# Value and gate chunk of three attention bodies as a seven-product pair, token sums made earlier, bodies unrolled

**Profile.** One profiled execution on the slowest core, in us unless ns is written; L12 is line 12 of the kernel. 1 busy time (PEld: TensorE's weight loads), 2 busy tenths in 40 slices (PEclk: granted clock), 3 DMA queues, 4 the chain that ended last, 5 costly groups with the idle time before them and its releaser, 6 DMA issues.

```text
span 1156.4 us, 14201 instructions
## 1 busy us (share of the span) xinstructions
PE 1149.4 (99%) x5253; PEld 955.8 (83%) x5253; DVE 842.6 (73%) x1064; ACT 580.8 (50%) x715; POOL 44.4 (4%) x37
## 2 busy tenths in 40 slices
PE   8999999999999999999999999999999999999998
PEld 7788888888888888888888888888888888888887
DVE  6686588576567567567566666789769858988997
ACT  6565545445445545535444454545535544554643
POOL 1110000000010000000000000000000000000000
PEclk9999999999999999999999999999999999999999
DMA  9998789658577587677678786755865685485872
GB/s 335 316 287 297 259 269 330 216 189 288 194 237 268 196 272 250 214 256 234 244 240 264 246 262 204 229 171 174 291 209 182 238 262 166 162 291 182 271 243 104
DMA packets 147944, 276.00 MB, mean 239 GB/s; under 512 B 9709, under 2 KB 32933, under 8 KB 147888
## 3 DMA queue, kind: packets, MB, share of 16 engines
q1 hardware_dynamic: 135808, 258.31, 66.5%
q10 hardware_dynamic: 11600, 16.87, 4.9%
q0 software_dynamic: 480, 0.07, 0.0%
HBM read 251.34 MB, written 26.24 MB: 240 GB/s over the span
## 4 chain that ended last, share of the span: by engine, by line
PE 99%; DMA 0%; DVE 0%; issue 0%
PE acc L1721 26%; PE acc L1725 26%; PE acc L1729 26%; PE acc L1958 3%; PE acc L1954 3%; PE acc L1960 3%; PE side L1926 1%; PE side L1929 1%; PE side L1931 1%; PE acc L1929 1%; PE acc L1926 1%; PE acc L1931 1%; PE side L1958 1%; PE side L1960 1%; PE side L1954 1%; PE side L1760 1%
## 5 line engine op out<-in xcount | busy, mean ns | idle before, releaser
L1085 DVE TENSOR_TENSOR w_lo<-w_raw,w_hi 128x1024 fp32r<-128x1024 f32 x261 | 317.9, 1221 | 206.0 <-ACT w_hi L699 205.3
L699 ACT ACTIVATE w_hi<-w_raw 128x1024 fp32r<-128x1024 f32 x261 | 276.0, 1059 | 308.3 <-PE acc L1729 289.5
L1721 PE MATMUL acc<-w_hi,hT_hi 128*128 128x512 f32 x956 | 257.0, 391 | 0.0
L1725 PE MATMUL acc<-w_lo,hT_hi 128*128 128x512 f32 x956 | 255.6, 389 | 0.0
L1729 PE MATMUL acc<-w_hi,hT_lo 128*128 128x512 f32 x956 | 255.6, 389 | 0.0
L1725 PEld LDWEIGHTS acc<-w_lo,hT_hi 128*128 128x128 f32 x956 | 179.4, 188 | 37.5
L1729 PEld LDWEIGHTS acc<-w_hi,hT_lo 128*128 128x128 f32 x956 | 179.4, 188 | 37.4
L1721 PEld LDWEIGHTS acc<-w_hi,hT_hi 128*128 128x128 f32 x956 | 178.1, 188 | 36.9 <-issue 0.9
L1595 DVE TENSOR_TENSOR w_lo<-w_raw,w_hi 128x1024 fp32r<-128x1024 f32 x128 | 155.4, 1219 | 44.0 <-ACT w_hi L1013 43.7
L1013 ACT ACTIVATE w_hi<-w_raw 128x1024 fp32r<-128x1024 f32 x128 | 134.4, 1057 | 102.3 <-PE acc L1729 82.7
L1013 ACT ACTIVATE w_hi<-group 128x1024 fp32r<-128x1024 f32 x36 | 38.2, 1062 | 51.8 <-PE acc L1960 40.1
(11 more groups left out here) (274 smaller groups left out, 1275.4 us busy)
## 6 DMA issues: line engine op xcount, KB each, us to landing
w_raw<-in_w_in_dram SPq DMA_DIRECT2D x130, 1024.0 KB, 5.8
w_raw<-in_w_mem_kv_dram SPq DMA_DIRECT2D x16, 1024.0 KB, 6.4
w_raw<-in_w_in_dram SPq DMA_DIRECT2D x27, 512.0 KB, 4.9
w_raw<-in_w_proj_a_dram SPq DMA_DIRECT2D x12, 1024.0 KB, 7.1
w_raw<-in_w_proj_m_dram SPq DMA_DIRECT2D x8, 1024.0 KB, 8.0
w_raw<-in_w_proj_b_dram SPq DMA_DIRECT2D x8, 1024.0 KB, 5.2
w_raw<-in_w_out_dram SPq DMA_DIRECT2D x16, 512.0 KB, 5.0
w_raw<-in_w_out_dram SPq DMA_DIRECT2D x8, 1024.0 KB, 6.9
```

The lines of the kernel that those rows point to most:

```text
L699: act.activation(whi[:, ring(u0, s)], raw[:, slot, UK * (s % 2):UK * (s % 2) + UK], ACT.Copy)\
L1085: dve.tensor_tensor(wlo[:, ring(u0, s)], raw[:, (l0 + s // 2) % RING, UK * (s % 2):UK * (s % 2) + UK], whi[:, ring(u0, s)].bitcast(F32), A ...
L1721: pe.matmul(banks[t][:], x_pair[0][:, k + j, toks[t]], whi[:, at, j], start=first and j == 0, stop=False)
L1725: pe.matmul(banks[t][:], x_pair[0][:, k + j, toks[t]], wlo[:, at, j], start=False, stop=False)
```

**Old kernel.**

| | us |
|---|---|
| median of 3 runs | 1159.37 |
| lowest, highest | 1159.24, 1159.64 |
| profiled execution, its own time | 1158.19 |
| its span (first to last instruction) | 1156.4 |
| TensorE busy | 1149.4 |
| VectorE busy | 842.6 |
| ScalarE busy | 580.8 |
| one attention body (5th, 6th, 7th) | 92.10 |

**Reference program.**

```python
h = _rmsnorm(x, norm_g)
proj = h @ w_in                       # q, k, v and gate z of each branch, forget gates, merge gates
oa = dilated_mixture(rms(qa), rms(ka), va)         # 12 heads of 128
ob = forgetting_attention(rms(qb), rms(kb), vb)    #  8 heads of 128
om = memory_attention(rms(qm), rms(km), vm)        #  4 heads of 256, keys and values from mem
u  = [(o * silu(z)) @ w_proj for each branch]
merged = sum(sigmoid(gate_i) * u_i)
out = x + merged @ w_out
```

**Patch.**

1. In the bodies g = 4, 5 and 6 the value and the gate chunk run together as a `Plan` named `VALUES`: six ordinary units of the value chunk, block 0, two units of the gate chunk, block 1, four units of the gate chunk. That is 20 units after the 16 of q and k, so that a body has 36 units.
2. The two blocks use the first half of the token sums, which are now made in body 3 at steps 7 to 9. The other half is made in the first merge step as before.
3. The products are folded from step 32 on: ScalarE copies p1 twice at step 32 and takes a sum into `v_sb` at step 33; VectorE makes two sums and a value tile at step 33, two sums and the other value tile at step 34. The gate chunk's sums are completed at steps 3 and 4 of the next body, its tanh is at 5 and 6 and its product at 7 and 8.
4. The bias transfer of these bodies is issued at step 33 instead of 28, after block 1.
5. Loads, ring positions and counts follow from tables (`BODY_AT`, `FREED`). The last three bodies are written out instead of looped, on all engines.

```diff
+U_TOKEN_SUMS = (7, 28)
+U_Z_TAKE, U_Z_TANH, U_Z_GATE = (3, 4), (5, 6), (7, 8)
+U_PRODUCTS, U_PAIRED_BIAS = (32, 33, 34), 33
+VALUES = Plan("000000s11s1111", (("c", 0, 4), ("c", 0, 8), ("c", 0, 12), ("s", 0, 0), ("c", 1, 4), ("s", 0, 2), ("c", 1, 8),
+                                 ("c", 1, 12)), 0, 7, ())
+FIRST_PAIRED = GROUPS - 3
+VALUES_S = 2 * CU
+PAIRED_U = VALUES_S + VALUES.len
...
+            def values_copied(g, s):
+                if s == U_PRODUCTS[0]:
+                    act.wait_ge(unit_used, START[g - GROUPS] + VALUES.s_end)
+                    act.wait_ge(turned, 2 * g + 2)
+                    act.activation(qn[:, 0], p1[:], ACT.Copy).then_inc(first_copied, 1)
+                    act.wait_ge(lo_done, START[g - GROUPS] + VALUES.s_end)
+                    act.wait_ge(pv_done, 2 * g)
+                    act.activation(v_sb[:, 0], p1[:], ACT.Copy, scale=rsx[:, 0:1]).then_inc(first_copied, 1)
+                if s == U_PRODUCTS[1]:
+                    act.wait_ge(value_sum, 4 * pairs_before(g) + 2)
+                    act.activation(v_sb[:, 1], qn[:, 1], ACT.Copy, scale=rsx[:, 1:2]).then_inc(second_copied, 1)
...
+                    if paired(g) and s >= VALUES_S:
+                        hi_pair(g - GROUPS, s - VALUES_S)
+                        values_copied(g, s)
+                    else:
+                        hi(u0, s, lc)
...
-                    if kind == "ab" and s == U_BIAS:
+                    if kind == "ab" and s == (U_PAIRED_BIAS if paired(g) else U_BIAS):
                         act.wait_ge(turn_out, 64 * (2 * g + 2))
+                        if paired(g):
+                            act.wait_ge(lo_done, START[g - GROUPS] + VALUES.s_end)
...
+            def values_folded(g, s):
+                n, f0 = pairs_before(g), 4 * pairs_before(g)
+                if s == U_PRODUCTS[1]:
+                    dve.wait_ge(first_copied, 2 * n + 1)
+                    dve.tensor_tensor(qn[:, 0], values_p6[:], qn[:, 0], ALU.add).then_inc(value_sum, 1)
+                    dve.wait_ge(value_sum, f0 + 1)
+                    dve.tensor_tensor(qn[:, 1], p7[:], qn[:, 0], ALU.add).then_inc(value_sum, 1)
+                    dve.wait_ge(first_copied, 2 * n + 2)
+                    dve.scalar_tensor_tensor(v_sb[:, 0], p2[:], rsx[:, 0:1], v_sb[:, 0], ALU.mult, ALU.add)\
+                        .then_inc(chunk_taken, 1)
+                if s == U_PRODUCTS[2]:
+                    dve.wait_ge(oz_lo, 2 * g)
+                    dve.tensor_tensor(z_sum[:, 0], p5[:], qn[:, 0], ALU.add).then_inc(value_sum, 1)
+                    dve.wait_ge(value_sum, f0 + 2)
+                    dve.tensor_tensor(z_sum[:, 1], p5[:], qn[:, 1], ALU.add).then_inc(value_sum, 1)
+                    dve.wait_ge(second_copied, n + 1)
+                    dve.scalar_tensor_tensor(v_sb[:, 1], p4[:], rsx[:, 1:2], v_sb[:, 1], ALU.mult, ALU.add)\
+                        .then_inc(chunk_taken, 1)
...
+                    if paired(g) and s >= VALUES_S:
+                        weight_sums(g - GROUPS, s - VALUES_S)
+                    if paired(g) and s >= VALUES_S:
+                        lo_pair(g - GROUPS, s - VALUES_S)
+                        values_folded(g, s)
+                    else:
+                        lo(u0, s)
...
+                if paired(a):
+                    pe.wait_ge(first_copied, 2 * pairs_before(a) + 2)
+                    pe.wait_ge(value_sum, 4 * pairs_before(a) + 4)
...
-            with pe.Fori(2, AB_GROUPS) as b:
-                body("ab", b + M_GROUPS, ("ab", b + M_GROUPS - 1, OZ_A + 4 * (b - 1)))
+            for b in range(2, AB_GROUPS):
+                body("ab", b + M_GROUPS, ("ab", b + M_GROUPS - 1, OZ_A + 4 * (b - 1)))
```

More of the change, by code:

```diff
@@ L182, in load_freed, with paired, pairs_before @@
 def load_freed(i):
-    n = max(m for m in LOAD0 if LOAD0[m] <= i)
-    return START[n] + (PLANS[n].ends[i - LOAD0[n]] + 1 if n else 2 * (i - LOAD0[n]) + 2)
+    return FREED[i]
+def paired(g):
+    return isinstance(g, int) and g >= FIRST_PAIRED
+def pairs_before(g):
+    return g - FIRST_PAIRED
 def block_load(n, j):
@@ L200, in blocks_done @@
 def blocks_done(n, j):
-    return sum(PLANS[m].blocks for m in range(1, n)) + j + 1
+    return sum(PLANS[m].blocks for m in PLANS if m < n) + j + 1
 def ring(u0, s):
@@ L288, in areas @@
     def areas(n):
+        if n < 0:
+            return halves(2048), part(5120, 3072).rearrange("p (i c) -> p i c", i=2)[:, :, 1024:1536], None
         if n < FIRST_OUT:
@@ L581, in _ @@
                 body("m", b + 1, b, (b + 1) * BODY_U, 2 * CU)
[L582 to L586, removed]
+            for b in range(1, AB_GROUPS):
+                body("a" if b < A_GROUPS else "b", b + M_GROUPS, b, BODY_AT[b + M_GROUPS], 2 * CU)
             def merge_first(u0):
@@ L933, in _ @@
[L933 to L944, removed]
@@ new lines, in body @@
+            def body(kind, g, attn):
+                u0 = BODY_AT[g]
+                for s in range(PAIRED_U if paired(g) else BODY_U):
+                    w = s // CU
+                    if paired(g) and s >= VALUES_S:
+                        attention(*attn, s)
+                        values_pair(g, s - VALUES_S)
+                        continue
+                    if attn is None:
+                        beside_first(s)
+                    else:
+                        attention(*attn, s)
+                    if s % CU == 0 and (attn is not None or w >= 2):
+                        chunk_free(4 * g + w)
+                    x_pair = hT
+                    if kind == "m" and w in (1, 2):
+                        x_pair = mT
+                        if fixed(g, 1) and s == CU:
+                            pe.wait_ge(pre["mT_lo"], 8)
+                    unit(u0, s, x_pair, UK * (s % CU), acc[w % 2], s % CU == 0, s % CU == CU - 1)
@@ L1964, in pair, with merge_first @@
+            def merge_first(attn):
+                u0, c = m0, c0
+                for s in range(3 * CU):
+                    if s % CU == 0:
+                        chunk_free(c + s // CU)
+                    attention(*attn, s)
+                    unit(u0, s, hT, UK * (s % CU), acc[s // CU % 2], s % CU == 0, s % CU == CU - 1)
+                projections(u0, 3 * CU, c, True)
             def pair(n):
```

537 lines of the change are left out of this document (307 added, 230 removed).

**Outcome.** The kernel needs nearly the same time, 0.46% more.

| | before | after |
|---|---|---|
| median of 6 runs | 1159.30 | 1164.72 |
| lowest, highest | 1158.37, 1159.64 | 1162.97, 1165.12 |
| profiled execution, its own time | 1158.19 | 1162.97 |
| its span | 1156.4 | 1161.2 |

After by before is 1.0046, with a 95% interval of 1.0033 to 1.0059: slower by 5.4 us, and by more than the 0.2% that this kernel's measurement can tell. The forecast was 1163.6 us, and slower as the likeliest sign.

A forecast was written before the change was run, and what follows sets the result against it. TensorE, busy 1149.4 of 1156.4 us, was taken as the bound. Matmuls -4.08, k wait +3.1 and fold wait +5.25 sum to +4.3 us, giving 1163.6 us; likeliest case's range 1161.3 to 1166.1, wider range 1157 to 1167.

The forecast's parts named there:

- fold wait: Units 34 and 35 after block 1: high half waits behind ScalarE's copies and VectorE's sum; 1.75 us per body, 5.25 in three.
- k wait: Block 1, unit 30: halves queue behind the split of k until turned k lands; 1.4, 1.1 and 0.6, 3.1 us in all.
- 18 matmuls: TensorE's stream in three bodies: 192 matmuls become 186 in each, at 0.2267 us apiece, 4.08 us off.
- unrolling: Two jumps back removed on each engine; the trace shows no hole at the first, so nothing was taken for it.
- Token sums and bias: Sums in body 3, at most 5.3 us of VectorE under a 6.5 us lead, and bias transfer issued at step 33: no cost.
- rival 3: Neither wait appears, TensorE's stream stays closed over the fold: 1155.3 us; chance 0.16.
- the landing: Turned k read back 9.7, 9.4 and 9.3 us after its turn, there 26.9, 26.6 and 26.1 us after unit 16 starts.
- Only the fold: Rival: k lands by 25.5 us each time, so only the wait after block 1 remains: 1160.5 us; chance 0.16.
- Only k: Rival: the fold chain is shorter than forecast, so only the wait for turned k remains: 1158.4 us; chance 0.07.
- Rival 5: VectorE becomes the bound of the blocks, 6.3 us against TensorE's 4.76; 0.5 us per body missed, 1165.1 us; chance 0.05.
- Rival 4: Transfers collide, k's read takes 5.9 us in every body: 6.7 us more, 1170.3 us or part of it; chance 0.06.

The follow-up runs named there:

- shift_k31: Changed kernel with both moves: ScalarE's p1 copies and scaling copy one step later, and the split of k at step 31; 1154.95 us, ratio 0.9965.
- k_31: Changed kernel with the split of k at step 31 instead of 29 in the three paired bodies, on ScalarE and VectorE; 1161.02 us, ratio 1.0019.
- fold_shift: Changed kernel with ScalarE's two p1 copies at step 33 instead of 32 and its scaling into v at 34 instead of 33; 1159.93 us, ratio 1.0008.
- b_unrolled: Kernel before the change with its last three bodies written out on all engines, nothing else; 1159.32 us, ratio 1.0001.
- k_28: Changed kernel with the split of k at step 28 instead of 29 in the three paired bodies; 1173.17 us, ratio 1.0116.
- v_late: Changed kernel with only ScalarE's scaling of the sum into v moved from step 33 to step 34; 1162.28 us, ratio 1.0029.

**Why the prediction was right, and where its sizes were off.**

**The two waits, by medians.** shift_k31 is the kernel with neither; k_31 adds the fold wait, fold_shift the k wait, after both.

| term | predicted | alone | beside the other |
|---|---|---|---|
| 18 matmuls | -4.08 | -4.06 (shift_k31 to before) | |
| unrolling | 0 | +0.31 (b_unrolled to before, interval holds 0) | |
| fold wait | 5.25 | 6.07 (k_31 to shift_k31) | 4.79 (after to fold_shift) |
| k wait | 3.1 | 4.98 (fold_shift to shift_k31) | 3.70 (after to k_31) |

Together the waits are 1164.72 - 1154.95 = 9.77 us, where 8.35 were predicted; 1.28 us less than the two alone. That may be no effect at all: the column "alone" compares runs beside one before, while "beside the other" sets after against another, and each ratio's interval is 1 us or more to either side. The rows show no overlap: from block 1 to the next body are 12.85 to 12.87 us in after, in k_31 and in k_28 alike, whether k was late or not.

That the forecast came within 1.1 us of 1164.72 is in small part luck: both waits were forecast too low, by 1.4 us together, while the kernel without them came out at 1154.95 instead of 1155.3, 0.3 us the other way. The lower end of the forecast's range was added up wrong: 30% off both waits (8.35 x 0.7 = 5.85) gives 1161.1, not 1161.3, which changes nothing here.

**Matmuls and pace.** Right, once nothing waits: 4.06 us by medians, whose interval is over 1 us to either side, so that the 0.02 us of difference is luck; but also 90.75 us a body for the 90.74 forecast, and that is measured to a hundredth.

**Unrolling.** Right. The Trainium skill ("Runtime: NRT & Kernel Launch", Instruction fetch mechanics) gives branch stalls as a reason to unroll; here the ratio of 1.0001, and bodies of 92.10 and 92.11 us with and without the loop, show none on the path that sets the end.

**Token sums and bias.** Right: bodies 0 to 3 take as long as before (370.88 us from the first ordinary unit). The bias transfer, moved behind block 1, costs nothing either: with both waits gone the bodies have no hole.

**The fold wait.** Mechanism, place and releaser were as forecast, step by step: copies at F+0.20 and F+0.69 (forecast +0.20 and +0.70), the low half of unit 33 until F+3.58 (F+3.60), the second sum until F+4.90 (F+4.9), the hole ahead of unit 34. What was low is the size, 1.97 us per body in the profile against 1.75, 5.9 against 5.25 in three. Unit 33's low pass, forecast at zero, cost 0.13 us; unit 34 began at 657.39, F+6.66, where the high half was forecast to end at F+6.5, and its own low pass lost more than the 0.35 us forecast, 0.5 (3.21 us from 657.39 to 660.60 instead of 2.72). The alternative that the merge steps' quarter of a microsecond of slack spoke for, no loss at all (rival 3), fell, and v_late shows why: what the merge steps don't have is the copy that waits for a sum of VectorE's, 1.16 of the 1.97 us.

**The k wait.** The chain was right: block 1, released by ScalarE and then VectorE, with ScalarE idle until k lands, and nothing where k lands by 25.5 us (24.75 and 24.8 cost nothing, 26.9 cost 1.5; forecast for 26.9 were 1.4). The term that was off most is the landing. I took 9.7, 9.4 and 9.3 us from the turn to the read. The grouped rows of the two ends of k's way in v_late are these (of the two times behind the lengths, the first is the start in the first body, the second that in the last one; the turns of q lie between them in the upper row):

```profile
L1230 DVE STREAM_TRANSPOSE group<-group x5: 1237/1239/1241, 446.4 to 632.0; 128x1024 f32<-128x1024 f32 x5
L529 SPq DMA_DIRECT2D group<-turned_k x3: 343/343/343, 456.3 to 642.0; - x3
```

That is 9.9 and 10.0 us, and 9.4 in the body between. In fold_shift the three are 10.1, 9.9 and 9.9, in k_31 10.2, 10.0 and 9.9, in k_28 10.3, 9.8 and 10.1, in shift_k31 9.1, 10.2 and 9.4. Only the profiled execution of after has 7.8, and in two bodies. So its 1.5 us of k wait is most likely a lucky draw and the 3.7 by medians the usual size, which also fits this execution's being 1.75 us under the median of its kernel; that the other five executions of after read k later is inferred from this, since they were not profiled.

fold_shift's profile takes the size apart. k is there 27.1, 26.6 and 26.9 us after unit 16, where 26.9, 26.6 and 26.1 were forecast: 1.0 us more in three bodies. The chain behind the landing is longer too, by 0.13 us a body: the forecast's own formula gives 1.6, 1.1 and 1.4 us for these landings, and 1.77, 1.28 and 1.52 were lost. Together 4.6 us instead of 3.1; the last 0.4 us to the 4.98 by medians lie within their intervals.

**The rivals.** Only the fold (1160.5) is k_31: 1161.02. Only k (1158.4) is fold_shift: 1159.93. Neither (1155.3) is shift_k31: 1154.95. Rival 5, VectorE as the bound of the blocks, fell: with k and fold out of the way no wait is left inside a block. Rival 4 was not seen: in after, fold_shift, v_late and k_28, where ScalarE waits for k, its reads landed 3.4 to 3.8 us after their issue in all twelve bodies.

**What to carry to other kernels.**

On an engine that works in order, a wait put between two pieces of lookahead costs as much as the awaited chain is longer than the lookahead that is left. So put a consumer of a late sum or a late transfer behind the next half, not ahead of it. Two moved steps turned a kernel that was 5.4 us slower into one that is 4.1 us faster, with the same arithmetic. Work a change with fewer matmuls out in two parts, what leaves TensorE's stream and which new waits stand ahead of the next halves, and try the order with all of them moved behind those halves before judging the change itself.

**What the runs showed of the hardware that was not expected.**

**The clock fell behind a short hole.** In k_28, after the hole of 1.91 us and within that of 0.72 us shown above, TensorE's granted clock fell to half (windows as above; the clock is the third column from the end; if it fell once in the window of 460, the mean of 0.90 puts that near 461.6, an estimate):

```profile
460.00:462.00 2.00, 0.73 (x2) 0.30 (x2) 2.00 (x2) 2.00 (x3) 0.00 (x0) 0.90 0.39 152
462.00:464.00 2.00, 1.77 (x4) 1.48 (x5) 2.00 (x3) 1.57 (x2) 0.00 (x0) 0.50 0.32 66
464.00:466.00 2.00, 2.00 (x6) 1.52 (x6) 1.58 (x2) 0.00 (x0) 0.00 (x0) 0.50 1.03 398
466.00:468.00 2.00, 2.00 (x7) 1.52 (x6) 0.00 (x0) 0.00 (x0) 0.00 (x0) 0.50 0.16 60
```

0.50 is the lower of the engine's two levels, 1.2 GHz of 2.4, and the pace agrees: 0.43 us from matmul to matmul (462.82, 463.25) instead of 0.2267. The 17 matmuls from the first one behind the hole took 7.85 us (460.78 to 468.63); the same 17 in the last body, where the granted clock stayed at 1.00, took 5.00 (656.59 to 661.59) with the same wait for the low half in them. So the clock cost 2.85 us here. In the middle body, with holes of 1.53 and 0.72 us, it fell too (0.64 and 0.50 in the windows of 560 and 562), and the same 17 matmuls took 6.55 us, 1.55 more than at full clock. In the last one it did not fall:

```profile
656.59 0.50 PE L2028 MATMUL acc<-w_hi,hT_hi 128*128 128x512 f32 x1 [1.82 <-ACT w_hi L996]
...
658.04 0.51 PE L2031 MATMUL acc<-w_lo,hT_hi 128*128 128x512 f32 x1 [0.72 <-DVE w_lo L1569]
```

A hole of about this size can thus cost 2.85 us, 1.55 us or nothing on top of itself, and the length of the hole alone does not decide: 1.53 us was followed by the lower clock, and 1.82 us was not. What does decide, no run here shows. The Trainium skill ("TensorE: Matmul & The Clock Gate", Part 1) names the same two rates, and has the clock fall for want of work. These rows agree in two of the three bodies, where the clock fell during a hole and stood at the lower rate behind it; the third has the holes without the fall. In the runs of after, fold_shift, k_31, v_late and shift_k31, whose profiles show no hole in these bodies longer than 0.92 us, the mean clock was 0.999 or 1.000 in every run.

**The way through DRAM varies.** Four writes of the turned k and the read behind them took 6.5 us from the first issue to the read's in one body of after (447.10 to 453.59) and 8.4 in the next (539.82 to 548.25), with nothing changed between the two. The issues of the writes themselves were spread over 2.0 us in the one and 3.4 in the other, and the writes landed after 4.8 and 5.7 us (medians of four). Over the profiles of the six paired kernels the read was issued 7.8 to 10.3 us after the turn. In this kernel a step with less than 2 us to spare against this transfer waits in some executions and bodies and not in others.
